# A hybrid encoder layer on eight cores: the loads of the second pass's x and of the memory no longer wait for a piece of w_in

**Profiler page.** How to read it: one execution, slowest core, us unless ns; L and a number is a source line. 1 busy time by engine, 2 the same in 40 slices (tenths; PEclk the granted TensorE clock), 3 DMA queues, 4 the chain that set the end, 5 groups by cost and what they waited for, 6 DMA issues and landing times.

```text
span 581.0 us, 8477 instructions; the slowest of 8 cores (575.7 to 581.0 us)
## 1 busy us (share of the span) xinstructions
PE 494.1 (85%) x2481; PEld 228.0 (39%) x2481; DVE 336.2 (58%) x495; ACT 268.0 (46%) x524; POOL 17.6 (3%) x66
## 2 busy tenths in 40 slices
PE   1485958697999799996999699996999699998993
PEld 1243424352454335442454235442454245443441
DVE  3101457538492748638491849648491849545766
ACT  6223165663437534553437534553437443444532
POOL 5100000000000000000000000000000000000000
PEclk9878887897999979997999979997999989998998
DMA  9999935430004400262004400252004001320026
GB/s 209 153 159 231 192 56 182 156 135 36 37 38 180 146 36 38 86 210 104 37 37 182 146 37 36 102 200 98 37 37 182 0 37 47 119 91 36 38 95 268
DMA packets 21967, 61.68 MB, mean 106 GB/s; under 512 B 2217, under 2 KB 8482, under 8 KB 21922
## 3 DMA queue, kind: packets, MB, share of 16 engines
q1 hardware_dynamic: 14818, 52.22, 25.1%
q0 software_dynamic: 7104, 8.91, 10.7%
HBM read 53.26 MB, written 16.78 MB: 121 GB/s over the span
## 4 chain that ended last, share of the span: by engine, by line
PE 49%; DVE 22%; issue 12%; DMA 10%; ACT 5%; DVEq 1%; POOL 1%; ACTq 0%; SPq 0%; POOLq 0%
PE ps_all L301 34%; PE ps_all L397 11%; DMA w_in_sb<-w_in 8%; DVE tpost L767 4%; DVE sB L708 4%; DVE hb L657 2%; DVE sA L708 2%; DVE sA L713 2%; ACT junk L444 2%; DVE sA L704 2%; DVE xT L669 1%; PE ps_all L282 1%; DVE R L754 1%; DVE xr L772 1%; DVE ta L737 1%
## 5 line engine op out<-in xcount | busy, mean ns | idle before, releaser
L301 PE MATMUL ps_all<-xT,w_in_sb 128*128 128x512 bf16 x1408 | 331.7, 398 | 16.7 <-DMA w_in_sb<-w_in 15.1
L301 PEld LDWEIGHTS ps_all<-xT,w_in_sb 128*128 128x128 bf16 x1408 | 141.8, 102 | 200.2 <-issue 54.5
L397 PE MATMUL ps_all<-w_out_sb,YT 128*128 128x512 bf16 x512 | 115.1, 379 | 1.0 <-DVE xT L669 1.0
L444 ACT ACTIVATE junk<-ps_all 128x1024 bf16<-128x1024 f32 x32 | 32.7, 1023 | 110.2 <-PE ps_all L397 110.2
L397 PEld LDWEIGHTS ps_all<-w_out_sb,YT 128*128 128x128 bf16 x512 | 49.8, 98 | 62.4 <-issue 3.1
L767 DVE SCALAR_TENSOR_TENSOR tpost<-ps_all,rstd_y,postw_bc 128x1024 f32<-128x1024 f32 x32 | 41.0, 1280 | 55.1 <-ACT rstd_y L452 54.8
L657 DVE TENSOR_SCALAR hb<-xin,rstd_in 128x1024 bf16<-128x1024 f32 x32 | 22.3, 758 | 74.4 <-ACT rstd_in L452 74.4
L772 DVE TENSOR_TENSOR xr<-tpost,xr 128x1024 f32<-128x1024 f32 x32 | 39.2, 1226 | 8.9 <-DVE tpost L767 5.4
L361 PE MATMUL ps_all<-qb,kT 64*128 64x512 bf16 x64 | 11.6, 417 | 33.3 <-DVE tpost L767 33.3
L708 DVE SCALAR_TENSOR_TENSOR sB<-sA,wcol 128x525 f32<-128x525 f32 (+1 forms) x48 | 36.5, 760 | 5.4 <-DVE sA L704 0.5
L439 ACT ACTIVATE xcs<-ps_all 128x512 f32<-128x512 f32 x24 | 14.5, 605 | 50.1 <-PE ps_all L301 49.8
(11 more groups left out here) (87 smaller groups left out, 326.0 us busy)
## 6 DMA issues: line engine op xcount, KB each, us to landing
xin<-x SPq DMA_DIRECT2D x32, 512.0 KB, 6.4
xr<-x SPq DMA_DIRECT2D x32, 512.0 KB, 5.8
out<-xr SPq DMA_DIRECT2D x32, 512.0 KB, 2.7
w_in_sb<-w_in POOLq DMA_DIRECT2D x3, 768.0 KB, 26.1
w_in_sb<-w_in POOLq DMA_DIRECT2D x1, 1792.0 KB, 22.0
w_in_sb<-w_in POOLq DMA_DIRECT2D x1, 1536.0 KB, 47.3
w_out_sb<-w_out POOLq DMA_DIRECT2D x5, 256.0 KB, 62.3
E<-w_kv POOLq DMA_DIRECT2D x1, 1024.0 KB, 55.8
```

The costliest lines, as they stand in the source:

```text
L301: ins = e.matmul(ps[:, b, :], lhsT=w, rhs=xT[c % 2][:, kb, :], start=(kb == 0), stop=(kb == KB - 1))
L397: ins = e.matmul(ps[:, b + half, :], lhsT=YT[c % 2][:, kb, i * 128:(i + 1) * 128], rhs=w_out_sb[:, kb, half * 512:(half + 1) * 512], start ...
L444: e.activation(out=out, in_=src, func=AF.Square, accum_out=acc).then_inc(s_sq)
```

**Starting point.**

| what | value |
| --- | --- |
| time, median of 3 runs | 583.89 us (583.74 to 585.55) |
| time of the profiled execution | 582.59 us |
| its span on the slowest core (core 7); all cores | 581.0 us; 575.7 to 581.0 us |
| TensorE busy | 494.1 us (85%) |
| VectorE busy | 336.2 us (58%) |
| ScalarE busy | 268.0 us (46%) |
| chain that ended last, DMA w_in_sb<-w_in | 8% of the span |

**Reference program.**

```
h    = rmsnorm(x, pre_w)                     # x (4096, 1024) f32 per core
proj = h @ w_in                              # w_in (1024, 2816)
xc, bg, cg, gc, xp, gp, q, ga = split(proj)  # 384 each, but q and ga 256
y_conv = bg * conv3_causal(cg * xc)
y_pool = scale * groupwise_linear(trailing_mean(xp; 2, 4, 8, 16) - xp)
y_att  = softmax(q k^T / 8) v                # k, v = rmsnorm(mem) @ w_kv, 256 memory rows, 4 heads
y = concat(y_conv * silu(gc), y_pool * silu(gp), y_att * silu(ga)) @ w_out
out = x + rmsnorm(y, post_w)
```

**Patch.** One wait on SyncE is left out. Before, SyncE held back the four loads of the second pass's x (into xin) and the two loads of the memory (into xr) until the xc piece of w_in had landed. After, each load of x waits only until VectorE has read the block of the first pass that lies in its buffer, and the loads of the memory follow at once. Each of the six loads is 512 KB.

More of the change, by code:

```diff
@@ L852, in _ @@
             e.dma_start(out=xr[3][0:96, 0:384], in_=pscale_d.partition_broadcast(96)).then_inc(s_poolw, 16)
-            e.wait_ge(s_win["xc"], 16)
             for i in range(4):
```

**After the run.** The edit hardly moved the run time (+0.42%).

| | before | after |
| --- | --- | --- |
| time, median of 9 runs each | 584.25 us | 586.88 us |
| ratio of after to before | | 1.0042, 95% interval 1.0025 to 1.0059 |
| profiled execution, its time | 582.59 us | 586.37 us |
| span of its slowest core | 581.0 us (core 7) | 584.8 us (core 0) |
| mean span of the eight cores | 578.6 us | 581.3 us |

What follows compares the result with a forecast made beforehand. Until about 58 us the loading of w_in was taken to bound the kernel. A start 2.5 us later less 2.1 us regained ends the stage about 0.4 us later: 584.3 us predicted, range 582.0 to 587.0 us.

Steps and rivals of the forecast that it cites:

- no difference as the likeliest case: Whole kernel: the time stays the same, given a chance of 0.52, against 0.17 for faster and 0.31 for slower.
- nobody needs x sooner: Second pass: ScalarE first reads the new x at 80.74 us, long after it lands in either order.
- the gp piece lands 9.6 us later: Loading of w_in: six loads at 43.5% of 22 us go ahead; TensorE's first long run starts near 40.2, not 30.57 us.
- the last piece pays only 2.3 us: End of w_in loading: some 5.2 us at 43.5% that used to land behind it; the piece lands near 60.6 us.
- the run of 88 starts 2.5 us later: Matmuls behind the bg and cg piece: two 8 us waits become one of up to 17 us, start 2.5 us later.
- gains 2.1 us back: Run of 88: without idling before it, TensorE takes 19.6 us at the pace of the run of 24, not 21.74.
- The way to a faster end: x slows the gp piece by less than 9.6 us, last piece near 59 us, matmuls at full pace: about 582.0 us.
- the sum of +0.4 us: Stage ending with the 88 matmuls: ends about 0.4 us later than before, and everything behind shifts by that.
- a clock that gives nothing back: Run of 88: the clock returns none of the 2.1 us, and the time is 586.4 us.

**Why the prediction was right in its range and too low in its sum.**

The main cause of the slowdown: all 3.15 MB of the second pass's x and of the memory now go ahead of the bg and cg piece of w_in, the last of its five, instead of 2.03 MB, and that piece lands 4.4 us later (61.5 against 57.1 us on the mean of the eight cores). The run of 88 matmuls that needs it starts 4.5 us later; it takes 1.7 us less because most cores no longer idle before it; the second pass starts 2.8 us later and nothing gives that back. On three cores, the slowest among them, TensorE waited for that piece. On the other five the piece was there up to 1 us before TensorE was through the fold, its last work in front of the 88: the same bytes had made the gp piece, at which that work begins, 9.9 us late. With the same loads held until the last piece had landed, the kernel took 0.9872 of the time before; with x early and only the memory held until then, 0.9981; with all of the bytes ahead of it in three different orders, 1.0034, 1.0042 and 1.0064.

The forecast was 584.3 us, within 582.0 to 587.0 us, with no difference as the likeliest case and a chance of 0.31 for slower. The time was 586.88 us, just inside the range, and the ratio 1.0042 (1.0025 to 1.0059): slower by a little, clear of the noise. Step by step:

- That nobody needs x sooner, so that no wait is removed for good: right. ScalarE read the new x at 80.74 us before and at 84.63 us after, on the slowest cores, each time behind the matmuls. Even when x was asked for only at 52.67 us, ScalarE read it at 73.11 us without a wait.
- That the gp piece lands 9.6 us later and TensorE is through the fold 20.7 us behind it, near 60.9 us: right. It was 9.9 us later, and the fold was done at 61.0 us on the mean. The 9.6 us were taken from the share of the 16 DMA engines that SyncE's queue had while both queues were busy. The Trainium skill ("DMA: Bandwidth & Descriptors", section "Issuing engines are not separate DMA queues") says that DMAs started by the scalar, sync or gpsimd engine end up on the same 16 engines and interleave. The trace agrees: from 12 to 42 us of the kernel after, on core 0, the packets of the queue that SyncE feeds took 31.6% of the time of 16 engines and those of the one that GpSimd feeds 77.7%, in one stretch (the packets' times add up to more than the span).
- That the last piece pays only 2.3 us, for what used to land behind it: this is the term that was mis-sized. It paid 4.4 us. The mechanism was the right one, but the size was read from core 7 alone, the slowest of the profiled execution. There 0.79 MB were left to land behind the last piece before the change, against 1.12 MB on the mean and 1.48 MB on core 0. At 3.0 to 3.4 us per MB, as the runs with 2.03 and 2.10 MB ahead give it, 1.12 MB is 3.4 to 3.8 us, an estimate; the rest of the 4.4 us, 0.6 to 1.0 us, stays open (one execution was profiled of each kernel).
- That the run of 88 starts 2.5 us later: it was 4.5 us on the mean. The absolute time was forecast well (60.9 us, measured 61.8 us); the base was not. The 58.4 us of core 7 before stood for cores whose mean was 57.3 us.
- That TensorE goes into the 88 matmuls without having idled and gains 2.1 us back: right on most cores, not on the one that set the time of the profiled execution. The five cores that did not idle took 18.9 to 19.2 us for them. On the slowest core of the kernel after, the last piece came 3.36 us behind the fold; the granted clock over the next 7.4 us was 0.69, and the run took 21.42 us where 21.74 us had been taken on the slowest core before. On the mean 1.7 us came back. The Trainium skill ("TensorE: Matmul & The Clock Gate", section "What's actually happening") says that the throttled clock is the default state and that activity releases it. The trace agrees in this: 0.69 behind an idle time of 3.36 us, 1.00 on a core that had not idled.
- The way to a faster end that the prediction named, that x slows the gp piece by less than 9.6 us and the end comes at 582.0 us (its own terms, a start 0.6 us later and 2.1 us gained, give nearer 582.4): it did not come. With x and the memory held until the gp piece had landed, that piece was not slowed at all, and the kernel was still slower, 1.0034 of before: the last piece landed at 60.6 us all the same.

So the sum of +0.4 us, 2.5 lost less 2.1 gained, was 4.5 lost less 1.7 gained, 2.8 us. Both terms erred to the same side. In the first, 1.1 of the missing 2.0 us are the base of one core taken for eight; in the second, 21.74 us was core 7's own run where the mean was 21.07 us, and one core still idled. That the time stayed inside the range is in part luck. The 586.4 us that the prediction gave for a clock that gives nothing back is nearest to the 586.88 us measured, but not for its reason: the clock gave back 1.7 us on the mean, and it was the start that came later.

One rival was not decided by the kernel after alone. There the late gp piece would by itself have held the 88 until 61.0 us (TensorE is only then through the fold), nearly as long as the last piece did, at 61.5 us; with only one of the two delays gone, most of the loss would have stayed. The other runs separate them. With the memory held until the xc piece, the gp piece came 3.8 us earlier, the last piece still landed at 60.8 us, and the kernel was no faster (1.0064, interval 1.0044 to 1.0083); with the six loads held until the gp piece, that piece was not late at all and the kernel was slower than before (1.0034). With the memory held until the last piece, the gp piece was still 6.7 us later than before, and the kernel was a little faster than before (0.9981, interval 0.9967 to 0.9996): TensorE was through the fold at 58.4 us, just as the last piece landed at 58.3 us.

**What to carry to other kernels.**

While the DMA engines are the limit, an early load is not free because its buffer is: what counted here is how many bytes go ahead of the last transfer that the engines wait for, and a load with slack belongs behind that transfer, not merely behind an earlier one (here 0.9872 of the time against 1, where the wait stood at the fourth of five pieces). The slack has an end: held that long, the second block of the memory was waited for on one core, by 1.13 us. Size such a term on all cores and not on one (0.79 MB on the core that was read, 1.12 MB on the mean). Idle time of some us in front of the run that needs the last such transfer costs twice, by itself and by the clock of that run (21.2 us behind 3.3 us of idle time, 19.1 us behind none); where TensorE idles a stage earlier, the clock can be back while that transfer is still under way (7.2 us of idle time, then 19.3 us).

**What the runs showed of the hardware.**

- Three orders of the same 3.15 MB among five pieces of w_in put the landing of the last piece within 0.9 us (60.6 to 61.5 us on the mean of the cores). A megabyte of the one queue delayed the last piece of the other by 3.0 to 3.4 us, in whatever order they met ((60.6 - 51.1) / 3.15 to (58.3 - 51.1) / 2.10).
- Where TensorE idled mattered more here than how long. With the six loads behind the gp piece it idled 8.54 us on one core before a run of 24 matmuls (23 recorded), which took 6.53 us at a granted clock of 0.78, where 5.34 us is usual; but the last piece was still on its way then, and on the mean of the cores the later 88 took 19.3 us. With the memory behind the xc piece it idled 3.31 us on the mean right before the 88 and these took 21.2 instead of 19.1 to 19.4 us. That made the second order the slower one (1.0064 against 1.0034) although the last piece landed within 0.3 us of the same time.
- Short idle times before the 88 had no one price: 0.96 and 1.73 us on two cores of the kernel after left the granted clock at 1.00 (19.15 and 18.94 us), while 1.58 us on core 0 of the run with the six loads behind the gp piece came with 0.93 and 20.36 us.
